# Weights cast in every group, norm scales behind the projections, a new first group and a halved last tile

### What is the reference?

```python
def rmsnorm(x, g):
    return x * lax.rsqrt(jnp.mean(x * x, axis=-1, keepdims=True) + EPS) * g

h = rmsnorm(x, norm1_g)                       # x: (4, 8192, 1024) float32
p = jnp.einsum('bsd,de->bse', h, w_in)        # 1024 -> 2560
b_gate, c_gate, xc, u, v = p[..., 0:512], p[..., 512:1024], p[..., 1024:1536], p[..., 1536:2048], p[..., 2048:]
y_a = b_gate * causal_depthwise_conv(c_gate * xc, conv_w)      # width 3
v = layernorm(v, gmlp_ln_g, gmlp_ln_b)
y_b = u * spatial_gating(v, gmlp_ws, gmlp_bs) # 8 heads, 128x128 position mixing
y = jnp.concatenate([rmsnorm(y_a, out_norm_conv_g), rmsnorm(y_b, out_norm_gmlp_g)], axis=-1)
x = x + jnp.einsum('bse,ed->bsd', y, w_out)   # 1024 -> 1024
h2 = rmsnorm(x, norm2_g)
a = jax.nn.relu(jnp.einsum('bsd,df->bsf', h2, w_up))           # 1024 -> 4096
x = x + jnp.einsum('bsf,fd->bsd', a * a, w_down)               # 4096 -> 1024
return rmsnorm(x, final_g)
```

### Which lines change?

1. No bf16 copies in DRAM: each weight piece is cast from float32 on its way into the ring in all four groups, by GpSimd-issued DMAs in program order. In the FFN each such DMA is issued behind a given matmul group.
2. V's weights come once as float32 on ScalarE's queue into the buffer of tile 2 and are cast by VectorE; V of tile 0 goes through the eight k-chunks in four PSUM banks as they arrive, V of tile 1 follows at once, and the convolution alternates between the two tiles. 120 matmuls on a constant run ahead of them.
3. norm1 and norm2 write `x * gain` in bf16 without the row statistics. The statistics are applied later: in the layernorm's epsilon, to C behind its projection, in the branch norms' epsilon, and in the ReLU's eviction, which moves from ScalarE to VectorE.
4. Sums of squares are added up in float32 on VectorE, with one statistics matmul per norm (not in the first group and the last tile).
5. The final norms of a group run inside the next group's FFN; norm1 of the next group runs inside this one's.
6. The last down-projection, its final norm and its stores run in two halves of 256 tokens.

```diff
-        def cast_piece_to_ring(i, dur=None, reads=(), tok=None):
-            name, sc, src, n = pieces[i]
-            slot = i % 4
-            S.add("pool", lambda e: e.dma_start(out=RING[slot][:, :, 0:n], in_=src),
-                  reads=list(reads), writes=wk(slot) + ([tok] if tok else []),
-                  dma_key=("cast", i), nbytes=4 * 128 * 8 * n, dur=dur)
-            save_piece(i)
-
-        def load_piece(i, g=1):
-            if g == 0:
-                return cast_piece_to_ring(i)
+        def load_piece(i, after=()):
...
+            src, n = pieces[i]
+            S.add("pool", lambda e: e.dma_start(out=RING[slot][:, :, 0:n], in_=src), reads=list(after), writes=wk(slot),
+                  dma_key=("cast", i), nbytes=4 * 128 * 8 * n, seq=True)
...
+        def sum_squares(src, src_keys, n, ones, gate=()):
...
+                S.add("act", lambda e, c=c, sq=sq: e.activation(out=sq[:, :], in_=src[:, c, :], func=AF.Square),
+                      reads=[src_keys[c]] + list(gate), writes=[skey])
+                if c == 0:
+                    continue
+                dst, dkey = (SSUM[si], tkey) if c == n - 1 else (acc, akey)
+                S.add("dve", lambda e, sq=sq, dst=dst: e.tensor_tensor(
+                    out=dst[:, :], in0=acc[:, :], in1=sq[:, :], op=ALU.add),
+                    reads=[akey, skey], writes=[dkey])
+            pe_group(SBANK, [(PS[SBANK][:, :], ones[:, :], SSUM[si][:, :], True, True)],
+                     reads=[tkey, ("const",)], seq=False, slack=0.4)
...
+        def gain_cast(m, gbase, k, eng, gate=()):
+            xb, hm = m % 3, m % 2
+            if eng == "act":
+                S.add("act", lambda e: e.activation(out=HT[:, hm, k, :], in_=X[xb][:, k, :], func=AF.Identity,
+                                                    scale=pcol(gbase, k)),
...
+            if m == 0:
+                for k in range(8):
+                    pe_group(banks, [(PS[banks[t]][:, :], HT[:, hm, k, t * 128:(t + 1) * 128], WV[:, k, 512:1024],
+                                      k == 0, k == 7) for t in range(4)],
...
-                S.add("act", lambda e, ri=ri, bank=bank: e.activation(out=RL[ri][:, :], in_=PS[bank][:, :],
-                                                                      func=AF.Relu),
-                      reads=[("ps", bank)], writes=[("RL", ri)])
+                S.add("dve", lambda e, ri=ri, bank=bank: e.scalar_tensor_tensor(
+                    out=RL[ri][:, :], in0=PS[bank][:, :], scalar=0.0, in1=RSF[hm][:, :], op0=ALU.max, op1=ALU.mult),
+                    reads=[("ps", bank), ("RSF", hm)], writes=[("RL", ri)], n=MT + 40)
...
+        for kh in range(4):
+            S.add("act", lambda e, kh=kh: e.dma_start(out=X[2][:, 2 * kh:2 * kh + 2, :], in_=wv[:, 2 * kh:2 * kh + 2, :]),
+                  writes=[("X", 2, 2 * kh), ("X", 2, 2 * kh + 1)], dma_key=("vl", kh), nbytes=4 * 128 * 1024)
...
+        for (i, q) in ((0, 0), (1, 2), (1, 0), (0, 1), (1, 3), (1, 1), (2, 0), (2, 1)):
+            cast_quarter(i, q, [("X", 1, 1)] if (i, q) == (0, 0) else [])
...
+        pe_group(SBANK, [(PS[SBANK][:, 0:128], ONESD[:, :], ONESD[:, :], True, True)] * 120, reads=[("const0",)],
+                 seq=False)
         for g in range(NGRP):
             mA, mB = 2 * g, 2 * g + 1
             last = g == NGRP - 1
...
+            if g == 0:
+                norm1(mA, "dadadada", pe_sum=2)
+                stage1_v(mA)
+                halo_norm()
+                norm1(mB, "dddddddd", pe_sum=2)
+                stage1_v(mB)
+                conv(mA, (0, 1))
+                conv(mB, (0, 1))
+                conv(mA, (2, 3))
...
+            else:
+                stage1_v(mA)
+                conv(mA, (0, 1, 2, 3))
+                y_norm(mA, "a")
+                stage1_su(mA)
+                y_norm(mA, "b")
+                stage1_v(mB)
+                conv(mB, (0, 1, 2, 3))
+                cast_quarter(4, 0)
+                cast_quarter(4, 1)
...
             out_proj(mA)
+            if g > 0:
+                cast_quarter(4, 3, [("X", mA % 3, 5)])
             norm2(mA)
             out_proj(mB)
...
             norm2(mB)
             for p in range(4):
...
+                ga, gb, gd = ("gate", g, p), ("gateb", g, p), ("gated", g, p)
+                ffn_up(mA, p, gate=[ga])
+                if p == 0:
+                    load_piece(5, [ga])
+                if p == 1:
+                    if g > 0:
+                        final(mA - 1, gate=[ga])
+                    if not last:
+                        load_x(mA + 2, reads=[ga])
+                if p == 2 and not last:
+                    norm1(mA + 2, gate=[ga], gains=False)
...
                 ffn_up(mB, p)
+                if last:
+                    tail_down_final(mB, p)
+                    continue
```

More of the change, by code:

```diff
@@ L64, in add @@
         op.prio = prio
+        op.seq = seq
+        op.slack = slack
+        op.nbytes = nbytes
         for k in reads:
@@ L111, in run @@
             t_free = {e: 0.0 for e in ENGS}
+            q_free = {"sp": 5.0, "pool": 8.0, "act": 5.0, "pe": 0.0, "dve": 0.0}
+            seqs = {e: [o for o in ops if o.eng == e and o.seq] for e in ENGS}
+            seq_at = {e: 0 for e in ENGS}
             order = []
@@ L135, in run @@
                 op.start = st
-                op.finish = st + op.dur
-                t_free[op.eng] = st + (0.1 if op.dma_key is not None else op.dur)
+                if op.dma_key is not None:
+                    t = max(q_free[op.eng], st + 2.0)
+                    other = max(q_free[q] for q in ENGS if q != op.eng)
+                    left = op.nbytes / (320e3 if op.eng != "pool" else 295e3)
+                    shared = max(0.0, min(other - t, 2.0 * left))
+                    t += shared + left - shared / 2.0
+                    q_free[op.eng] = t
+                    op.finish = t + 1.0 + op.slack
+                    t_free[op.eng] = st + (1.0 if op.eng == "pool" else 0.5)
+                else:
+                    op.finish = st + op.dur
+                    if not (ideal and op.eng in ("act", "dve")):
+                        t_free[op.eng] = op.finish
+                if op.seq:
+                    seq_at[op.eng] += 1
                 order.append(op)
@@ L140, in run @@
                     sc.npred -= 1
-                    rt = op.finish + lat
+                    rt = op.finish + (0.0 if op.eng == "pe" and sc.eng == "pe" else lat + sc.slack)
                     if rt > sc.ready_t:
@@ L147, in run @@
             return order
-        order = run(lambda op: (op.prio, -op.bl, op.idx), 0.0)
-        if self.two_pass:
+        order = run(lambda op: (op.prio, op.idx), 0.0, True)
+        for _round in range(1):
             total = max(o.finish for o in order)
@@ L159, in schedule @@
                 v -= op.dur
-                if op.eng == "pe" and op.start < v:
+                if op.eng == "pe" and op.seq and op.start < v:
                     v = op.start
                 ls[id(op)] = v
[L163 to L203, removed]
+            order = run(lambda op: (ls[id(op)] - (1e6 if op.eng == "pe" and not op.seq else 0.0), op.idx), 0.1)
         self.ops = order
@@ L357, in fn @@
                 return ins
-            dur = 0.03 + sum(max(r.shape[-1], 64) for (_o, _l, r, _a, _b) in mms) / 2300.0
-            S.add("pe", fn, reads=reads, writes=[("ps", bank)], dur=dur, prio=prio)
+            dur = sum(0.0025 + max(r.shape[-1], 96) / 2400.0 for (_o, _l, r, _a, _b) in mms)
+            banks = bank if isinstance(bank, list) else [bank]
+            S.add("pe", fn, reads=reads, writes=[("ps", b) for b in banks] + list(gate), dur=dur, seq=seq, slack=slack)
         def wk(slot, qs=(0, 1, 2, 3)):
@@ L442, in normalize @@
[L442 to L450 removed]
+                  reads=[wkey], writes=[wkey], n=n)
@@ new lines, in sum_squares_pe @@
+        def sum_squares_pe(src, src_keys, n, ones, c0):
+            for c in range(n):
+                S.add("act", lambda e, c=c: e.activation(out=ATY[:, MT * (c0 + c):MT * (c0 + c + 1)],
+                                                         in_=src[:, c, :], func=AF.Square),
+                      reads=[src_keys[c]], writes=[("ATY", c0 + c)])
+            for c in range(n):
+                pe_group(SBANK, [(PS[SBANK][:, :], ones[:, :], ATY[:, MT * (c0 + c):MT * (c0 + c + 1)],
+                                  c == 0, c == n - 1)],
+                         reads=[("ATY", c0 + c), ("const",)], seq=False, slack=0.4)
@@ new lines, in norm2, with halo_norm @@
+        def norm2(m):
+            xb, hm = m % 3, m % 2
+            xk = [("X", xb, k) for k in range(8)]
+            for k in range(8):
+                gain_cast(m, G2, k, "act")
+            sum_squares(X[xb], xk, 8, ONESD)
+            rstd_from_ms(RSF[hm][:, :], PS[SBANK][:, :], [("ps", SBANK)], ("RSF", hm), MT)
+        def halo_norm():
+            S.add("act", lambda e: e.activation(out=SQH, in_=XH, func=AF.Square),
```

(154 more changed lines are left out.)

633 lines of the change are left out of this document (314 added, 319 removed).

### What did one profiled run look like?

The page is one execution under the profiler, slowest core; times in us unless marked ns, Lnnn a source line. Parts: engine busy times, 40 slices in busy tenths (PEclk is TensorE's granted clock), DMA queues, the critical chain, the costliest instruction groups (busy, mean ns, idle before and its releaser), DMA issues.

```text
span 1418.0 us, 18208 instructions; the slowest of 8 cores (1406.8 to 1418.0 us)
## 1 busy us (share of the span) xinstructions
PE 1336.8 (94%) x6384; PEld 602.9 (43%) x6384; DVE 561.8 (40%) x915; ACT 610.7 (43%) x1093; POOL 24.3 (2%) x54
## 2 busy tenths in 40 slices
PE   1689999999999899999999999999999989999996
PEld 0234444444444344444444444444444434444442
DVE  3156631302475743112257562131147564311215
ACT  2434553153564471432555354415356436143252
POOL 1100000000000000000000000000000000000000
PEclk9899999999999999999999999999999999999998
DMA  9999975652173212210336311121117221131003
GB/s 219 156 215 188 209 159 134 171 135 74 60 259 115 103 60 68 110 60 30 120 117 239 119 60 60 60 86 63 60 60 238 102 77 60 61 118 60 0 1 119
DMA packets 39241, 156.26 MB, mean 110 GB/s; under 512 B 2288, under 2 KB 15728, under 8 KB 33520
## 3 DMA queue, kind: packets, MB, share of 16 engines
q1 hardware_dynamic: 20432, 130.98, 26.1%
q0 software_dynamic: 18720, 24.12, 11.5%
HBM read 138.31 MB, written 40.89 MB: 126 GB/s over the span
## 4 chain that ended last, share of the span: by engine, by line
PE 90%; DMA 4%; DVE 4%; issue 2%; ACT 0%; POOL 0%; DVEq 0%; ACTq 0%; POOLq 0%
PE PS L356 90%; DMA RING<-w_in 4%; DVE ATY L445 1%; DVE HT L445 1%; DVE X L445 1%; DVE SQ L427 0%; DVE T L580 0%; ACT SQ L425 0%; POOL RING L372 0%; ACT RS L415 0%; DVE X L645 0%; ACT RS L417 0%; DVEq L253 0%; DVEq L297 0%; DVE X L608 0%
## 5 line engine op out<-in xcount | busy, mean ns | idle before, releaser
L356 PE MATMUL PS<-HT,RING 128*128 128x512 bf16 x3072 | 682.6, 380 | 12.7 <-DMA RING<-w_in 11.4
L356 PE MATMUL PS<-ATY,RING 128*128 128x512 bf16 x2560 | 573.3, 382 | 16.4 <-DVE ATY L445 15.9
L356 PEld LDWEIGHTS PS<-HT,RING 128*128 128x128 bf16 x3072 | 300.2, 98 | 375.0 <-issue 16.7
L645 DVE TENSOR_TENSOR X<-PS,X 128x512 f32<-128x512 f32 x256 | 176.8, 691 | 553.3 <-PE PS L356 553.2
L356 PEld LDWEIGHTS PS<-ATY,RING 128*128 128x128 bf16 x2560 | 251.5, 98 | 323.5 <-issue 27.6
L629 ACT ACTIVATE RL<-PS 128x512 f32<-128x512 f32 x256 | 151.9, 597 | 430.5 <-PE PS L356 429.9
L425 ACT ACTIVATE SQ<-X 128x512 bf16<-128x512 f32 x192 | 115.9, 625 | 147.9 <-DVE X L645 47.2
L632 ACT ACTIVATE ATY<-RL 128x512 bf16<-128x512 f32 x256 | 158.9, 630 | 19.8
L445 DVE SCALAR_TENSOR_TENSOR HT<-X,PRM,RS 128x512 bf16<-128x512 f32 x128 | 86.2, 746 | 72.4 <-ACT RS L417 72.1
L356 PE MATMUL PS<-RING,HT 128*128 128x512 bf16 x256 | 62.3, 398 | 15.4 <-DVE HT L445 15.4
L427 DVE TENSOR_TENSOR SQ<-SQ 128x512 bf16<-128x512 bf16 x96 | 40.6, 423 | 72.3 <-ACT SQ L425 72.3
(11 more groups left out here) (56 smaller groups left out, 337.3 us busy)
## 6 DMA issues: line engine op xcount, KB each, us to landing
RING<-sc_up SPq DMA_DIRECT2D x12, 2048.0 KB, 7.8
RING<-sc_dn SPq DMA_DIRECT2D x12, 2048.0 KB, 7.9
X<-xT SPq DMA_DIRECT2D x32, 512.0 KB, 12.5
oT<-X SPq DMA_DIRECT2D x32, 512.0 KB, 4.4
RING<-w_up POOLq DMA_DIRECT2D x4, 2048.0 KB, 18.7
sc_up<-RING SPq DMA_DIRECT2D x4, 2048.0 KB, 6.9
RING<-w_down POOLq DMA_DIRECT2D x4, 2048.0 KB, 16.4
sc_dn<-RING SPq DMA_DIRECT2D x4, 2048.0 KB, 9.5
```

The lines of the kernel that those rows point to most:

```text
L356: ins = e.matmul(o, lhsT=l, rhs=r, start=st, stop=sp)
L645: S.add("dve", lambda e, dc=dc, bank=bank: e.tensor_tensor(out=X[xb][:, dc, :], in0=PS[bank][:, :], in1=X[xb][:, dc, :], op=ALU.add), read ...
```

### What were the times without the change?

| what | value |
|---|---|
| three timed executions | 1420.91, 1444.01, 1420.12 us; median 1420.91 us |
| profiled execution: span of the slowest core (its own time is not listed) | 1418.0 us |
| spans of the other seven cores | 1406.8 to 1417.6 us |
| TensorE busy | 1336.8 us, 94% |
| VectorE, ScalarE, GpSimd busy | 561.8, 610.7, 24.3 us |
| chain of work that ended last | TensorE 90%, DMA 4%, VectorE 4%, issue 2% |
| HBM read, written by the core | 138.31, 40.89 MB |

### What did the forecast say?

The prediction took TensorE, busy 94% of the span, to bound the kernel. Savings of 40 (start), 15 (borders), 18 (statistics) and 4 us (end) sum to 77 us, giving 1343 us, range 1322 to 1368 us.

### Faster or slower?

Faster: a run takes 6.1% less time than it did.

The changed kernel takes 1336.02 us (median of five executions; 1420.82 us before, measured beside it). The ratio of the two is 0.9391, with a 95% interval from 0.9375 to 0.9407: 6.1% faster, some 86 us.

A forecast was written before the change was run, and what follows sets the result against it.

The forecast's parts named there:

- The start: First group, before the output projection: 65 us were lost, about 25 us expected after the change, 40 us saved.
- The group borders: TensorE's 31.8 us idle before output projection and V, roughly 24 us recurring in later groups: 15 us saved.
- The statistics: Statistics matmuls in the whole kernel: 160 shrink to some 75; 85 at 0.214 us save 18 us.
- The end: After the last matmul's start, 11 us before the kernel's end: half the width saves perhaps 4 us.
- The rival: Casts at 32 us a piece: TensorE waits some 5 us for each of 36 later pieces, about 1524 us; chance 0.03.

### Why was the prediction right?

The prediction was 1343 us, within 1322 to 1368, and the kernel takes 1336. The main cause of the gain is what it named: TensorE sets the time everywhere, and the change takes idle time (81.2 us before, 20.7 us after, of a gain of 86.9 us between the two profiles) and statistics matmuls off it. That TensorE sets the time was shown by adding work: with 105 statistics matmuls put back the kernel took 25.5 us more, where their own time is 22.7 us.

The start. The prediction counted 65 us lost before tile B's output projection, expected 25 us after, and took 40 as won. Measured: tile A's output projection moved from 135.90 to 98.88 us, 37.0 us, and a wait of 2.60 us ahead of tile B's went too. The size was right; of its reasons, V of both tiles in front is the large one and V's weights beside x the small one. With only the tile order of the first group put back, the kernel took 1353.65 us, 20.7 us more, and with the gating weights also loaded early it was 19.7 us more; with the old load path on top of the old order it was 25 us more, so with that order the path holds about 4 us (with the new order the old path was not run). What counts is having V of both tiles, and then both tiles' use of each weight quarter, ahead of the quarters that are still landing: without it TensorE stood 7.4 us in one wait, and 22.2 us in all waits of the kernel, against 7.0. The other 12 us of the 37 fit the waits for the norm1-scaled tile in the old trace, 7.25 and 6.80 us, which the late scales remove; that share was read, not run by itself.

The group borders. The prediction counted 31.8 us of waits for norm results, put 24 of them in the later groups and took 15 us as saved. The count was wrong: 14.05 of the 31.8 us lie ahead of V in the first group, and only 14.6 us recur in the later groups. That its 15 us came out near the length of the waits was luck. Nor was the price right: the borders gave back 23 us, because the waits, 17.2 us with the one in the first group, had slow matmuls behind them, 6.6 us in all.

The credit was wrong in part as well. Nearly all of these waits stood ahead of the two tiles' output projections, for the branch norms, and they went, as the traces read, because the branch norms now come earlier: in the second group the last statistics matmul of tile A ran 5 us ahead of its output projection (467 and 472 us) and now runs 31 us ahead of it (392 and 424 us), and that of tile B ran 12 us behind the start of tile A's output projection and now runs 5 us behind it. That order was not run by itself in the later groups. The scales behind the projections did not remove these waits: with norm1 of the later groups and norm2 scaled in front again, no wait for the branch norms came back. That kernel took 31.6 us more, but in a new place, ahead of the up-projection (18.4 us of waits, and slow matmuls behind them), where the old kernel had no wait. The late scale of norm2 is what makes the single statistics matmul affordable: seven serial sums and then a scaling pass of 5.4 us do not fit into the other tile's output projection. With norm2's scale in front and four pipelined statistics matmuls, the kernel took 1343.38 us in one execution, some 10 us more. For norm1 in the later groups the late scale pays nothing that a trace shows: its tile is ready ahead of V either way, since norm1 runs inside the FFN.

The statistics. Forecast: 160 to 75 matmuls, 18 us. Measured: 59 of full and 16 of half width, 93 fewer in full widths, 20 us at 0.216 us. The Trainium skill, in "TensorE: Matmul & The Clock Gate", section "Wait — 56ns, not 53.3ns?", gives 215.7 ns between two matmuls of 512 columns at full clock; this trace agrees, with 80 in a row in 17.43 us.

The end. Forecast: 4 us. Measured: the last FFN matmul ends 8.4 us before the end instead of 14.7 us, 6.3 us won, and halving the width cost next to nothing on TensorE (128 matmuls of 256 columns, 0.109 us apart).

The rival, casts that keep TensorE waiting, did not come: a 2 MB piece of the weights lands 17 to 19 us after its issue, against 27.6 us in which two tiles use one piece (128 matmuls at 0.216 us), and no weight load stands among TensorE's waits although the core reads half as much again. Casts against saved copies were not run by themselves, so nothing is shown of a gain or loss of that part beyond the absent wait.

The sum of 77 us fell 10 us short of the 86.9, and most of that is the border term: start 37, borders 23, statistics 20 and end 6 were measured, for 40, 15, 18 and 4 in the sum. A wait can cost more than its length: with the scales in front, the 32 matmuls behind a wait of 4.12 us took 9.77 us instead of 7.07 us, with a mean granted clock of 0.71 over the 11 us from there. Over the whole kernel the slowest core's mean granted clock rose from 0.985 to 0.996 as the waits went.

### What carries over to other kernels?

Where the matmul engine is busy nearly all the time, look for the work that can be put in front of a load that is still under way: taking two tiles side by side through the weights as they land was worth 20 us here, a faster path for the first weights about 4 with the tiles one after the other. A statistics matmul costs its full time there, but the serial sum that replaces them lengthens the norm; move the scale behind the projection where that norm is next on the path, and leave it in front where the norm has a whole stage to run in. Price a wait at its length plus the slow matmuls that may follow it: here 17.2 us of short waits at the borders cost 23 us.

### What did the runs show of the hardware?

The price of a wait was the surprise. Behind a wait of 7.40 us, 32 matmuls took 8.86 us, behind 4.12 us 9.77 us, where 7.07 us is the rule. After the second of them the granted clock averaged 0.71 over 11 us, between its two levels of 2.4 GHz and 1.2 GHz, and 0.98 over the 14 us before. Shorter waits did this too, but not each time. Of the old kernel's four waits of 2.60 us at the output projection, three were followed by 16 matmuls in 5.19 to 5.30 us and one by the usual 3.61; one of 1.85 us had such a tail, those of 1.76 and 1.91 us had none. The granted clock averaged 0.84 to 0.87 over the 11 to 13 us behind the four that had it and 1.00 over the 11 us behind the other three, so the length of a wait alone does not tell its price. The Trainium skill, in "TensorE: Matmul & The Clock Gate", section "What's actually happening", says that the clock halves when the engine was idle; these traces agree that it falls behind idle time, and do not show what decides it behind the short waits.

Casting all weights from float32 in every group, on eight cores at once, took the casting queue to 47.9% of the DMA engines' time (11.5% before) and left the landing of a 2 MB piece at 17 to 19 us.
